# Norm chains in column halves, another order behind the router's logits, identity products in TensorE's waits, and the last but one expert store from SyncE's queue

## The diff under test

- **Norms.** The norm of the first tile (`first`) does both of its passes for columns 0 to 511 and then for columns 512 to 1023, with gain and bias loaded in halves. The norms behind the output projection (x1) and behind the experts (x2) write their last pass in halves, each with its own signal, and TensorE turns each half when its signal has come. For x1, and for tile 0 of x2, the addition of each half is followed at once by the statistics of that half. Products with the first tile, and those of the gate, start on the first half of `xT`.
- **Order behind the logits.** Of `project(0)`, only the first half stays ahead of the last x1 tile; the second moves behind the last logits. `rank` comes ahead of `project(2)`, and `seat` ahead of both halves of `project(4)`. The second half of the last x1 tile is copied by VectorE, not by ScalarE.
- **Identity products.** TensorE gets 20 products of 128 columns at the start, 4 of 256 columns ahead of the turn of the first gathered expert rows, and 2 of 256 columns ahead of the turn of tile 0 of x2. Their results aren't read.
- **Store.** The store of the last but one round goes out from SyncE, ahead of the loads of the last round's down weights. The stores of the earlier rounds stay on ScalarE; they are now written at the start of the following round.

```diff
-            e.dma_start(emb_lnp[:, 0, :], a["ln_emb_g"].partition_broadcast(P)).then_inc(embg_in, 16)
-            e.dma_start(emb_lnp[:, 1, :], a["ln_emb_b"].partition_broadcast(P)).then_inc(embb_in, 16)
+            for n, cols in enumerate((slice(0, 512), slice(512, D))):
+                e.dma_start(emb_lnp[:, 0, cols], a["ln_emb_g"][cols].partition_broadcast(P)).then_inc(embg_in[n], 16)
+                e.dma_start(emb_lnp[:, 1, cols], a["ln_emb_b"][cols].partition_broadcast(P)).then_inc(embb_in[n], 16)
...
+                def store_before_last():
+                    hold(ye_done, 2 * (base + mid) + 1)
+                    e.dma_start(ygd[bass.ds((mid - 1) * P, P), :], ye).then_inc(y_out, 16)
...
-                part_of("down", mid)
+                part_of("down", mid, True)        # calls store_before_last() ahead of its loads
...
             def turn_tile(l, name, ready, t):
-                pe.wait_ge(ready, TILES * l + (MIX_AT[t] if name == "x1" else t) + 1)
                 for s in range(2):
                     key = (name, t, s)
+                    if name != "x0":
+                        pe.wait_ge(ready, 2 * (TILES * l + (MIX_AT[t] if name == "x1" else t)) + s + 1)
+                    elif l == 0 and t == 0 and s == 0:
+                        pe.wait_ge(first_half, 1)
+                    else:
+                        pe.wait_ge(ready, TILES * l + t + 1)
...
             pe.wait_ge(ident_bias, 16)
+            for _ in range(20):
+                pe.matmul(bank[7][:, 0:P], ident[:], ident[:], start=True, stop=True)
...
                     turned(l, ("x0", t, 0))
-                    turned(l, ("x0", t, 1))
...
                     for kc in range(KC):
+                        if kc == 4:
+                            turned(l, ("x0", t, 1))
...
                 part_sums(2)
-                project(0)
+                project(0, (0,))
                 logits(2)
                 turn_tile(l, "x1", x1_ready, 3)
                 part_sums(3)
                 logits(3)
+                project(0, (1,))
                 project(1)
-                project(2, (0,))
...
-                project(2, (1,))
+                project(2)
                 project(3)
-                project(TILES - 1, (0,))
                 key = ("seat",)
...
-                project(TILES - 1, (1,))
+                project(TILES - 1)
...
+                for _ in range(4):
+                    pe.matmul(bank[0][:, 0:KC * 32], ident[:], w_rt[:].rearrange("p c e -> p (c e)"), start=True, stop=True)
                 turn_rows(0)
...
+                for _ in range(2):
+                    pe.matmul(bank[5][:, 0:KC * 32], ident[:], w_rt[:].rearrange("p c e -> p (c e)"), start=True, stop=True)
                 turn_tile(l, "x2", x2_ready, 0)
...
-                with sc.Fori(0, mid) as k:
-                    rows_half(k + 1)
-                    ...
-                    store(k)
+                hidden_round(0)
+                with sc.Fori(1, mid) as k:
+                    store_before(k)
+                    hidden_round(k)
...
-            def norm(number, t, ready, lnp, first=False):
+            def norm(number, t, ready, lnp, first=False, add=None):
                 for n in range(2):
+                    if add is not None:
+                        add(n)
+                        ve.drain()
                     ve.bn_stats(st[0:r, n, :], x[0:r, t, n * 512:(n + 1) * 512])
...
                 if first:
-                    ve.wait_ge(embg_in, 16)
+                    for n, c in enumerate(halves):
+                        ve.wait_ge(embg_in[n], 16)
+                        ve.scalar_tensor_tensor(x[0:r, t, c], x[0:r, t, c], mv[0:r, t, 0:1], lnp[0:r, 0, c], ALU.subtract, ALU.mult)
+                        ve.drain()
+                        ve.wait_ge(root_got, number + 1)
+                        ve.wait_ge(embb_in[n], 16)
+                        ve.scalar_tensor_tensor(x[0:r, t, c], x[0:r, t, c], rr[0:r, 0:1], lnp[0:r, 1, c], ALU.mult, ALU.add).then_inc((first_half, ready)[n], 1)
+                    return
...
-                ve.scalar_tensor_tensor(x[0:r, t, :], x[0:r, t, :], rr[0:r, 0:1], lnp[0:r, 1, :], ALU.mult, ALU.add).then_inc(ready, 1)
+                if ready is x_ready:
+                    ve.scalar_tensor_tensor(x[0:r, t, :], x[0:r, t, :], rr[0:r, 0:1], lnp[0:r, 1, :], ALU.mult, ALU.add).then_inc(ready, 1)
+                    return
+                for c in halves:
+                    ve.scalar_tensor_tensor(x[0:r, t, c], x[0:r, t, c], rr[0:r, 0:1], lnp[0:r, 1, c], ALU.mult, ALU.add).then_inc(ready, 1)
...
+                key = ("x1", MIX_ORDER[-1], 1)
+                filled(l, key)
+                ve.tensor_copy(xT[:, 4:8, span(MIX_ORDER[-1])], quad(B(key), P)).then_inc(free[use(key)], 1)
```

More of the change, by code:

```diff
@@ L123, in bank_plan @@
     late += turn(0) + [("wo", 2, 0)] + turn(1) + [("wo", 2, 1)] + turn(4) + [("wo", 3, 0), ("wo", 3, 1)] + turn(2)
-    late += [("pT", t) for t in range(TILES)] + project(0) + turn(3)
-    late += project(1) + project(2)[:1] + [("rank",)] + project(2)[1:] + project(3) + project(4)[:1] + [("seat",)] + project(4)[1:]
+    late += [("pT", t) for t in range(TILES)] + project(0)[:1] + turn(3) + project(0)[1:]
+    late += project(1) + [("rank",)] + project(2) + project(3) + [("seat",)] + project(4)
     late += [("last", t, n) for t in range(4) for n in range(2)] + [("x2", 0, 0), ("x2", 0, 1)]
@@ L401, in encoder_step @@
         consts_in = sem("consts_in")
-        embb_in = sem("emb_bias_in")
+        embb_in = [sem(f"emb_bias_in{n}") for n in range(2)]
         biasc_in = sem("bias_consts_in")
         emb_in = [sem(f"emb_in{t}") for t in range(TILES)]
-        embg_in = sem("emb_gain_in")
+        embg_in = [sem(f"emb_gain_in{n}") for n in range(2)]
         small_in = sem("small_in")
@@ L412, in encoder_step @@
         ple_in = sem("ple_in")
-        ready0 = sem("setup_ready")
         y_zeroed = sem("result_rows_zeroed")
@@ L423, in encoder_step @@
         x_ready = sem("x_ready")
+        first_half = sem("first_tile_half_ready")
         x1_ready = sem("x1_ready")
@@ L428, in encoder_step @@
         sig_done = sem("sig_done")
-        u_done = sem("u_done")
         conv_done = sem("conv_done")
@@ L719, in entry, with part_of @@
                     return e.value_load(ctl[0:1, bass.ds(2 + table * MAXROUND + k, 1)], min_val=lo, max_val=hi)
-                def part_of(name, k):
+                def store_before_last():
+                    hold(ye_done, 2 * (base + mid) + 1)
+                    e.dma_start(ygd[bass.ds((mid - 1) * P, P), :], ye).then_inc(y_out, 16)
+                def part_of(name, k, last_round=False):
                     front = bass.ds(l * NE + entry(0, k, 0, NE - 1), 1)
@@ L726, in part_of @@
                     new_last = entry(3, k, 0, 1)
+                    if last_round:
+                        store_before_last()
                     for n in range(2):
@@ L1453, in _ @@
                     turned(l, ("x2", t, 0))
-                    turned(l, ("x2", t, 1))
                     for n in range(2):
@@ L1459, in _ @@
                             if n == 0:
+                                turned(l, ("x2", t, 1))
                                 pe.wait_ge(hw_zero, 1)
@@ L1469, in _ @@
                             u = ("pg", n, kc // 4)
+                            if n == 0 and kc == 4:
+                                turned(l, ("x2", t, 1))
                             if t == 0 and kc % 4 == 0:
@@ L1666, in x1_turned, with projected @@
                 def x1_turned(t):
-                    for s in range(2):
+                    for s in range(1 if t == MIX_ORDER[-1] else 2):
                         key = ("x1", t, s)
                         take(l, key, xT[:, 4 * s:4 * s + 4, span(t)], quad(B(key), ROWS[t]))
+                    if t == MIX_ORDER[-1]:
+                        filled(l, ("x1", t, 1))
                     sc.dma_start(xd[t * P:t * P + ROWS[t], :], x[0:ROWS[t], t, :]).then_inc(x1_out, 16)
-                def projected(t):
-                    for n in range(2):
+                def projected(t, halves=(0, 1)):
+                    for n in halves:
                         key = ("pp", t, n)
@@ L1692, in _ @@
                 parts_copied(MIX_ORDER[-2])
-                projected(0)
+                projected(0, (0,))
                 x1_turned(MIX_ORDER[-1])
@@ L1697, in _ @@
                 sc.activation(rt[:, 3, :], rt[:, 1, :], ACT.Exp).then_inc(rt_exp, 1)
+                projected(0, (1,))
                 for t in range(1, TILES):
@@ L1722, in result, with store_before @@
                     sc.activation(ye[:, 0:512], bank[5][:, :], ACT.Copy).then_inc(ye_done, 1)
-                def store(k):
-                    sc.wait_ge(ye_done, 2 * (base + k + 1) + 1)
-                    sc.dma_start(ygd[bass.ds(k * P, P), :], ye).then_inc(y_out, 16)
+                def store_before(k):
```

(28 more changed lines are left out.)

## The computation

```python
def channel_block(x, mix, p_l, ...):
    x = layer_norm(ALPHA * x + mix, ln1_g, ln1_b)                     # "x1"
    f = moe(x)                                                        # router, top 2 of 16 experts
    x = layer_norm(ALPHA * x + f, ln2_g, ln2_b)                       # "x2"
    return x + sigmoid(x @ w_ple_gate + b_ple_gate) * (p_l @ w_ple_proj)

xp, xs = layer_norm(x_prompt, ln_emb_g, ln_emb_b), layer_norm(x_sample, ln_emb_g, ln_emb_b)   # "x0"
for l in range(2):
    mix = concat(attention(x), retention(x), convolution(x)) @ w_out[l]   # all from x @ w_in[l]
    x = channel_block(x, mix, p[l], ...)
```

## The kernel as it stood

| | us |
|---|---|
| time before, median of 3 runs | 1457.88 (1455.03 to 1462.08) |
| time of the profiled execution | 1456.27 |
| its span | 1454.4 |
| TensorE matmul busy | 1397.7 (96% of the span) |
| VectorE busy | 597.5 (41%) |
| ScalarE busy | 272.1 (19%) |
| mean granted clock of TensorE | 0.993 of full speed |
| DMA, mean rate | 220 GB/s |

### Its profile

The page is one execution under the profiler, slowest core; times in us unless marked ns, Lnnn a source line. Parts: engine busy times, 40 slices in busy tenths (PEclk is TensorE's granted clock), DMA queues, the critical chain, the costliest instruction groups (busy, mean ns, idle before and its releaser), DMA issues.

```text
span 1454.4 us, 20358 instructions
## 1 busy us (share of the span) xinstructions
PE 1397.7 (96%) x7002; PEld 700.7 (48%) x7002; DVE 597.5 (41%) x1212; ACT 272.1 (19%) x663; POOL 117.8 (8%) x137
## 2 busy tenths in 40 slices
PE   7999999998999999999999999999989999999898
PEld 3787446553333333333457874464533333333344
DVE  5077775465311010106630767754653110101366
ACT  2111335212110100011121113352121101000111
POOL 3100000110000000003000000001100000000300
PEclk9999999999999999999999999999999999999999
DMA  9714103354699999948031141033545999999831
GB/s 299 267 62 134 46 1 120 145 193 159 249 379 399 426 427 427 376 189 296 1 132 59 59 140 40 1 120 145 196 156 192 359 426 415 426 427 427 314 108 48
DMA packets 80939, 319.47 MB, mean 220 GB/s; under 512 B 12684, under 2 KB 15044, under 8 KB 56300
## 3 DMA queue, kind: packets, MB, share of 16 engines
q1 hardware_dynamic: 66772, 272.20, 48.2%
q0 software_dynamic: 9280, 29.68, 5.6%
q10 hardware_dynamic: 4824, 16.75, 2.9%
HBM read 404.05 MB, written 29.67 MB: 298 GB/s over the span
## 4 chain that ended last, share of the span: by engine, by line
PE 85%; DMA 5%; DVE 4%; issue 2%; ACT 1%; DVEq 1%; POOL 0%; SPq 0%; ACTq 0%; POOLq 0%
PE psum L1379 22%; PE psum L954 12%; PE psum L1406 10%; PE psum L1022 8%; PE psum L1472 8%; PE psum L1238 8%; PE psum L924 4%; DMA region<-in_w_exp_up_dram 3%; PE psum L1358 2%; PE psum L892 2%; PE psum L871 2%; PE psum L1007 1%; PE psum L1044 1%; PE psum L1295 1%; PE psum L1394 1%
## 5 line engine op out<-in xcount | busy, mean ns | idle before, releaser
L1379 PE MATMUL psum<-ring,xT 128*64 128x512 f32 x800 | 357.3, 599 | 6.3 <-issue 4.4
L1380 PE MATMUL psum<-region,xT 128*64 128x512 f32 x800 | 357.6, 599 | 0.0
L1379 PEld LDWEIGHTS psum<-ring,xT 128*64 128x64 f32 x800 | 107.5, 138 | 224.8 <-issue 221.9
L1406 PE MATMUL psum<-ring,region 128*64 128x512 f32 x400 | 178.0, 597 | 4.7 <-issue 3.0
L1407 PE MATMUL psum<-region 128*64 128x512 f32 x400 | 178.1, 598 | 0.0
L954 PE MATMUL psum<-xT,ring 128*128 128x272 f32 x768 | 176.5, 393 | 0.0
L954 PEld LDWEIGHTS psum<-xT,ring 128*128 128x128 f32 x768 | 146.2, 191 | 29.6
L2261 DVE COPY region<-psum 128x512 f32<-128x512 f32 x23 | 15.9, 692 | 315.0 <-PE psum L1407 315.0
L1022 PE MATMUL psum<-ring,xT 128*128 128x512 f32 (+1 forms) x288 | 132.5, 603 | 0.9 <-DVE region L1921 0.9
L1472 PE MATMUL psum<-ring,xT 128*128 128x512 f32 x256 | 114.1, 602 | 1.9 <-DMA ring<-in_w_ple_gate_dram 1.1
L776 POOL TENSOR_TENSOR rr<-rq,half 128x1 f32<-128x1 f32 (+4 forms) x41 | 56.8, 1386 | 699.0 <-DVE rq L1786 268.1
(11 more groups left out here) (285 smaller groups left out, 1445.7 us busy)
## 6 DMA issues: line engine op xcount, KB each, us to landing
region<-in_w_exp_gate_dram SPq DMA_DIRECT2D x50, 1024.0 KB
ring<-in_w_exp_gate_dram SPq DMA_DIRECT2D x50, 1024.0 KB
region<-in_w_exp_up_dram SPq DMA_DIRECT2D x50, 1024.0 KB
ring<-in_w_exp_up_dram SPq DMA_DIRECT2D x50, 1024.0 KB
ring<-in_w_exp_down_dram SPq DMA_DIRECT2D x50, 1024.0 KB
region<-in_w_exp_down_dram SPq DMA_DIRECT2D x50, 1024.0 KB
ring<-in_w_in_dram SPq DMA_DIRECT2D x24, 1024.0 KB, 8.0
expert_results<-region ACTq DMA_DIRECT2D x23, 512.0 KB, 7.8
```

Of the source, the lines that this page charges most:

```text
L1379: pe.matmul(bank[b][front, :], xeT[:, kc, front], ring[:, BLOCK_SLOT[u], kc % 4, :], start=kc == 0, stop=kc == KC - 1)
L1380: m = pe.matmul(bank[b][last, :], xeT[:, kc, last], back[:, UNIT_ROOM[u], kc % 4, :], start=kc == 0, stop=kc == KC - 1)
L1406: pe.matmul(bank[5 + half][front, :], hT[:, 2 * n + q, front], ring[:, BLOCK_SLOT[u], 2 * q + half, :], start=n + q == 0, stop=n + q == 2)
```

## On the chip

Change in run time: -1.2%.

| | before | changed |
|---|---|---|
| time, median | 1458.05 us (1455.03 to 1462.08, 4 executions) | 1438.61 us (1438.0 to 1445.04, 4 executions) |
| ratio | 1 | 0.9882, 95% interval 0.9846 to 0.9917 |
| profiled execution | 1456.27 us, span 1454.4 us | 1445.04 us, span 1443.1 us |
| mean granted clock of it | 0.993 | 0.993 |

The changed kernel is faster, by 0.8 to 1.5%. Its profiled execution is the slowest of its four; the other three took 1438.0 to 1438.9 us at a mean granted clock of 0.998 or 0.999. Executed again later, beside each other, the two kernels differed by less: 1446.33 us (7 executions) beside 1460.27 us (18 executions), ratio 0.9911, interval 0.9875 to 0.9946.

What follows compares the result with a forecast made beforehand. TensorE, busy for 96% of the span, was taken as the bound, leaving its waits and half-clock products. Terms 3 + 3.2 + 5.2 + 3.5 = 14.9 us, of which 13.5 kept, gave 1444.4 us, between 1438 and 1452.

Steps and rivals of the forecast that it cites:

- Clock: Wait for the first gathered rows: keeping TensorE busy holds 22 us at 1.00, not 0.88; 2.6 us, 5.2 for both layers.
- Router's tail: Output projection to gather, each layer: half of a projection and parts of the norm leave the path; 1.6 us, 3.2 both.
- Start: First tile: twelve records at warm pace, about 5.5 instead of 7.85 us, turn of tile 1 held only by VectorE; 3 us.
- Behind the experts: Gap after the expert rounds: store from SyncE's queue 2.5 us, both x2 chains in halves 1 us; 3.5 us together.
- The store's part: Layer 1, behind the experts: store from SyncE's queue lets the gathers start about 2.8 us earlier; 2.5 us taken.
- The fear that the down weights would then come late: Last round: down weights arrive late behind the store, part of the slower case of about 1461 us; chance of slower 0.04.
- The halves' part: Behind the experts: both x2 chains in halves give 1 us.
- Given back: Expert rounds: near the limit of the weight loads, down weights behind the store, so 13.5 of 14.9 us are kept.

## Looking back

### Why the prediction was right, and where a step of it missed

**The outcome and its main cause.** A gain of 13.5 us (1444.4 us, range 1438 to 1452) was forecast. The kernel took 1438.61 us instead of 1458.05 at first, and 1446.33 us beside 1460.27 when both were executed again. TensorE was busy for 96% of the span before, so the gain had to come from its waits and from products at half clock, and it did. The main cause is the clock behind the gather of the first expert rows, the largest part of the gain: with TensorE idle there for 4.4 and 5.4 us, the next 22 us ran at a mean granted clock of 0.88 in both layers (one stretch at 0.5, which is 1.2 GHz, in the midst of 2.4 GHz); with four identity products in the wait they ran at 1.00. The stretch from the row numbers to the second round's rows fell from 24.20 to 22.1 us in layer 0 and from 24.98 to 21.8 us in layer 1, 5.3 us in all. With only identity products added to the kernel before (at all three places) it took 22.27 and 21.70 us; with only these four taken from the changed kernel it was 23.28 and 24.61 us.

**Clock, forecast 5.2 us, found 4.1.** The mechanism held. The term was over-sized, and that its stage gave 5.3 us all the same was luck. The forecast took 22 us at 0.88 instead of 1.00. From the turn of the first rows to that of the second, where the clock acts, it took 18.41 and 18.23 us before and 16.37 and 16.14 us in the changed kernel, 4.1 us less. The other 1.2 us lie ahead of that turn, nearly all in layer 1, where the turn came 6.69 us behind the row numbers before and 5.58 us in the changed kernel; with all identity products taken out of the changed kernel it was 5.41 us, so that part isn't theirs. And the fall of the clock isn't certain without the products: with all of them taken out, it came in layer 0 (0.92) and not in layer 1 (1.00), where TensorE had been idle for 2.4 us. With the products it came in none of the ten gathers profiled, without them in five of six. The Trainium skill, TensorE: Matmul & The Clock Gate, section "What's actually happening", has it that "the default state is throttled, and activity releases the throttle", and that the same kernel can differ from run to run in how many products it runs cold. The traces agree with both: the 20 identity products at the start of the changed kernel began at the slow pace, and took 7.60 us in one execution and 6.32 us in another.

**Router's tail, forecast 3.2 us, found 3.3.** From the output projection to the gather's row numbers it took 90.1 and 89.8 us instead of 91.5 and 91.8. With the norms of x1 and x2 whole again and the new order kept it took 90.71 and 90.72 us: the order (with VectorE's copy of the last half tile) carries 1.8 of the 3.3 us and the halves 1.5.

**Start, forecast 3 us, found 1.8 and 2.3.** This term was over-sized. It took the turn of tile 1 to be held only by VectorE, which ended that tile at 17.3 us. In the changed kernel VectorE ended it at 17.8 to 17.9 us, as its rows landed some 0.6 us later; why they did stays open. The turn came at 17.98 us when the kernel was executed again, instead of 20.31, which is the 2.3 us. In the first profile the 20 identity products took longer (from 4.57 to 12.17 us), held back a first turn whose first half was ready at 8.57 us, and tile 1 was turned at 18.55 us: 1.8 us. Fewer products are no way out: without any, or with 8 of them, the first tile was turned from 8.8 us on, TensorE then waited for weights that landed at 11.94 us, and the twelve records took 7.74 or 7.08 us instead of 5.42. The features' products began at 48.3 to 48.9 us with all 20 products, at 49.85 without any and at 49.20 with 8, from 50.64 before: 0.8 us are the halves', the rest the identity products'.

**Behind the experts, forecast 3.5 us, found 4.4 and 3.8, in part by other terms.** These sums are over both layers, in the two profiles of the changed kernel. 2.5 us of the forecast were the store's and 1 us the x2 norms' in halves. The store's part held, at about 2 us: on ScalarE's queue the 512 KB landed 8.67 us after their issue, beside the down weights on SyncE's queue (four loads of 1 MB), and the first gather of layer 1 waited for them; from SyncE, ahead of those weights, they landed after 2.7 us (median of both layers), the gather waited for the last up product alone, and the gap fell from 51.6 to 51.8 us (store on ScalarE, in two variants) to 49.2 to 49.7 us. The fear that the down weights would then come late found nothing: no wait for them shows. The Trainium skill, DMA: Bandwidth & Descriptors, section "Queues, rings and completion order", says that each DMA engine goes round between the queues that have work for it, packet by packet; the 8.67 us beside the weights and the 2.7 us ahead of them agree. In layer 0 the first gather had waited for the last up product before the change too, so nothing was to be had there. The halves' part missed: with whole norms the gap took 49.76 us in layer 0 and 49.71 us in layer 1, against 49.4 to 49.5 and 49.15 to 49.72 with halves, so they give 0.3 and at most 0.6 us. In the first profile of the changed kernel the chain of waits of layer 0 goes through the gate's weights there (14.26 us of it), and a norm that ends sooner then waits for them.

The rest is a term that the forecast left out: the clock in this gap. Before, it fell behind the wait for the gate's weights in layer 1, and the gate's first sixteen records took 8.80 us; with only identity products added they took 7.11 us. Whether the two products ahead of that stage did it isn't shown. In the last down products the clock fell by chance, with or without them: where it did in layer 0, the gap took 51.0 to 51.1 us in every variant, against 49.4 to 49.8 us.

**Given back, forecast 1.4 us, found nothing.** The rounds run near the limit of the weight loads, and it was feared that they would swallow an earlier start. The stretch of rounds took 252.1 and 229.1 us before and 251.1 to 251.9 and 228.3 to 229.3 us in all variants. Every load waits for a slot that TensorE frees, so the likely reason is that the loads moved with it; no run tests that.

**What the forecast did not have: the retention stage.** In one execution this stage runs at full clock, in the next at half clock for 14 to 17 us. Of 16 passes profiled, 8 had such a stretch, in every variant but the kernel before, whose one profile had none; the mixers then took 220.6 to 222.5 us instead of 215.7 to 216.1, 5 to 7 us more. In the same changed program it was layer 0 in one profile and layer 1 in the other. So the times come in steps: the eleven executions of the changed kernel fall on 1438.0 to 1438.9 us (clock 0.998 or 0.999, four of them), 1445.0 to 1447.5 us (0.992 or 0.993, five) and above; of the 18 of the kernel before in the last comparison, five took 1450.7 to 1454.2 us (0.993 or 0.994) and twelve 1458.6 to 1464.5 us (0.985 to 0.989). Compared step with step, the change gives about 14 us: 1438.0 to 1438.9 beside 1450.7 to 1454.2 us, and 1445.0 to 1447.5 beside 1458.6 to 1464.5 us. The first measurement shows 19 us most likely because it drew three of four executions of the changed kernel from its fastest step; the clocks of the four of the kernel before (1455.0 to 1462.1 us) aren't on record, and its profiled execution took 1456.27 us without such a stretch. That 1444.4 us lies between the two medians of the changed kernel, 1438.61 and 1446.33 us, is in part luck, as the forecast had no such steps. The stages that the change touches give 1.8 + 3.3 + 5.3 + 4.4, or 14.8 us, in the first profile. That the change alters the odds of these stretches isn't shown: four of eleven executions of the changed kernel were in the fastest step, and 14 of 53 of the kernel before; nor did any run try to keep the clock in the retention stage itself.

### What to carry to other kernels

Where TensorE bounds the kernel and waits for a few microseconds, look at the granted clock of the window behind the wait (here 2.0 us were lost behind a wait of 4.4 us); a few products into a free bank, sized to end before the wait does, can win it back. A store that something waits for goes ahead of the bulk loads in their own queue, not beside them in another, and splitting a chain pays only where that chain ends last. Before a change of one per cent is judged, compare the granted clock of each execution, as a stretch that falls by chance can be worth half of it.

### What the runs showed of the hardware that was not expected

- The same 363 matmul records took 28.76 or 34.63 us of TensorE's time, at a granted clock of 1.00 or 0.82, in two profiled executions. TensorE's waits in that stage are 1.0 us or less each, and many of its products have only 64 columns.
- At the very start the granted clock doesn't tell the pace. The window from 8.5 to 12.6 us of the kernel before has 1.00 in that column, while the eight transposes of its first turn took 1.94 us instead of the 1.07 us that another tile's turn took at 340.94 us; only the duration of a record shows it there.
- A clock just won can be lost at once. With 8 identity products ahead of it, the first turn began at the slow pace (its first record took 450 ns) and ended at the full one (273 ns); then the clock fell to 0.57 in the window from 12 to 16 us, behind 4 us in which TensorE was busy for 1.76 us, and the first tile's twelve records took 7.08 us.
